# Sixteen of the 22 tiles of a down projection as seven block products, and one modulation part summed in the stage before

## The edit

For 16 of the 22 tiles (two groups of 8: tiles 6 to 13 and 14 to 21) each pair of column chunks is computed by seven block products over halves of tokens, columns and tiles. The other six tiles are multiplied directly, and the products of two of their four blocks come first in the pair. VectorE makes the differences of weights for each pair and group and, once, the sums of the hidden blocks. Modulation part (1, 0) is summed in the up projection, one tile every second step; its tiles and sums lie in ring slots 5 and 6, as the ring is now cut to four. The other parts' tiles go to `hT`, their sums to `hT`, `tmp` and `big`, and their loads and sums are spread anew.

```diff
+NARROW_0 = 4
...
+        SEVEN_BANK = {"y0": 0, "z": 1, "y1": 2, "x0": 3, "x1": 4, "w": 5}
+        SEVEN_INTO = {"p1": "x0", "b21": "x0", "t2": "x1", "t1": "y0", "t3": "w", "t4": "y1", "b22": "y0",
+                      "dx0": "x0", "dy0": "y0", "dz": "z", "dy1": "y1"}
+        def quarter(t):
+            return t.rearrange("p (k s) -> p k s", k=4)
+        DN_PLAN = 4 * [["dz", "dy1", "p1", "t2", "t3", "t1", "t4", "b21", "dx0", "dy0", "b22"]]
+        DN_NEEDS = {"t2": 1, "t1": 1, "t3": 2, "b22": 3}
+        DN_HS = [[quarter(wring[:, s + x // 2, D * (x % 2):D * (x % 2) + D]) for x in range(4)] for s in (4, 7)]
+        DN_WS = [wring[:, s, :].rearrange("p (t k n) -> p t k n", t=4, k=4) for s in (9, 10)]
...
+        UPW, UP_SUM = [wring[:, 5, 0:D], wring[:, 5, D:]], [wring[:, 6, 0:D], wring[:, 6, D:]]
         LATEW, LATE_SUM = [wring[:, 9, 0:D], wring[:, 9, D:], wring[:, 10, 0:D]], [wring[:, 11, 0:D], wring[:, 11, D:]]
-        ACC = [at_half[6:8], at_half[3:5], at_half[5:7], at_half[7:8], at_half[8:9], at_half[9:10],
-               LATE_SUM[0:1], LATE_SUM[1:2]]
...
+            def seven(tag, w, source, groups, direct, plan, needs, hs, ws_of, waits, hooks):
+                for p in range(4):
+                    names = [(name, g) for name in plan[p] for g in ([0] if name[0] == "d" else range(len(groups)))]
+                    into = [SEVEN_INTO[name] for name, g in names]
+                    held = {}
+                    for at, (name, g) in enumerate(names):
+                        if g == 0 and (p, name) in hooks:
+                            hooks[p, name]()
+                        what = "direct" if name[0] == "d" else g
+                        if what not in held:
+                            k0, k1 = direct if what == "direct" else (groups[g], groups[g] + 8)
+                            PAIR_SLOT[tag, p, what] = len(stream)
+                            held[what] = slot(colsrc(w, 256 * p, 256, k0, k1)).rearrange("p (k n) -> p k n", n=256)
+                        x = into[at]
+                        first, final = x not in into[:at], x not in into[at + 1:]
+                        if first:
+                            claim((tag, x, p), SEVEN_BANK[x])
+                        bk, fl = bank[SEVEN_BANK[x]][:, 0:S], bank_full[SEVEN_BANK[x]]
+                        if name[0] == "d":
+                            ks = range(direct[0], direct[1])
+                            n0, t0 = {"dx0": (0, 0), "dy0": (P, 0), "dz": (P, S), "dy1": (0, S)}[name]
+                            mats = [held[what][:, k - direct[0], n0:n0 + P] for k in ks]
+                            movs = [source[k][:, t0:t0 + S] for k in ks]
+                            touched = ks
+                        elif name in ("p1", "b21", "b22"):
+                            kh, n0 = {"p1": (0, 0), "b21": (4, 0), "b22": (4, P)}[name]
+                            mats = [held[what][:, kh + k, n0:n0 + P] for k in range(4)]
+                            touched = () if name == "b22" else range(groups[g] + kh, groups[g] + kh + 4)
+                            movs = [hs[g][3][:, k, :] for k in range(4)] if name == "b22" else \
+                                [source[k][:, 0:S] for k in touched]
+                        else:
+                            t = int(name[1]) - 1
+                            mats = [ws_of(p, g)[:, t, k, :] for k in range(4)]
+                            touched = range(groups[g] + 4, groups[g] + 8) if name == "t4" else ()
+                            movs = [source[k][:, S:T2] for k in touched] if name == "t4" else \
+                                [hs[g][t][:, k, :] for k in range(4)]
+                            pe.wait_ge(G(f"{tag}_ws"), len(groups) * p + g + 1)
+                        if p == 0 and name in needs:
+                            pe.wait_ge(G(f"{tag}_hs{g}"), needs[name])
+                        if name == "b21" and g == 0:
+                            pe.wait_ge(G(f"{tag}_p1_out"), p + 1)
+                        if x == "y0" and name != "t1" and (at == 0 or into[at - 1] != "y0"):
+                            pe.wait_ge(G(f"{tag}_p5_out"), p + 1)
+                        inc = fl if final else None
+                        if name in ("p1", "t1") and g == len(groups) - 1:
+                            inc = G(f"{tag}_{'p1' if name == 'p1' else 'p5'}")
+                        for i, (mat, mov) in enumerate(zip(mats, movs)):
+                            if p == 0 and touched:
+                                waits(touched[i])
+                            last = i == len(mats) - 1
+                            mm(bk, mat, mov, first and i == 0, final and last, inc if last else None)
+                        rest = [q for q, _ in names[at + 1:]]
+                        if name[0] == "d" and not any(q[0] == "d" for q in rest):
+                            done()
+                        if name[0] != "d" and g == len(groups) - 1 and name in ("b21", "b22", "p1") and not any(
+                                q in ("b21", "b22", "p1") for q in rest):
+                            for _ in groups:
+                                done()
+                    if (p, "end") in hooks:
+                        hooks[p, "end"]()
...
+                if l == 0:
+                    hooks = {(0, "dy1"): late, (0, "t2"): banks_read, (0, "dx0"): lambda: reduce(1, 0),
+                             (0, "end"): lambda: turn_rows(1, 0), (2, "dz"): lambda: reduce(1, 1),
+                             (2, "dx0"): middle, (2, "end"): third_done, (3, "dx0"): lambda: reduce(1, 4)}
+                    seven("dn0", ffn_w_down[0], [big[:, j, :] for j in range(FC)], [6, 14], (0, 6),
+                          DN_PLAN, DN_NEEDS, DN_HS, lambda p, g: DN_WS[g],
+                          lambda j: pe.wait_ge(G("st_act0"), j + 1), hooks)
+                else:
+                    contract(("dn", l), ffn_w_down[l], [big[:, j, 0:T] for j in range(FC)], T,
+                             lambda j: pe.wait_ge(G(f"st_act{l}"), j + 1), late, between)
                 ring_now[0] = RING
                 PAIR_SLOT["back", l] = len(places) - 1
-                for i in range(NARROW, RING):
+                for i in range(NARROW if l else NARROW_0, RING):
...
-            ring_now[0] = NARROW
+            ring_now[0] = NARROW_0
...
+            def copy_p1(tag, part, p):
+                act.wait_ge(G(f"{tag}_p1"), p + 1)
+                if p >= 2:
+                    freed(act, (tag, "x1", p - 2))
+                A(part[p % 2][0], bank[SEVEN_BANK["x0"]][:, 0:S], ACT.Copy).then_inc(G(f"{tag}_p1_out"), 1)
...
+            copy_p1("dn0", PART, 0)
+            take_rows(1, 0)
+            copy_p1("dn0", PART, 1)
+            take_rows(1, 1)
+            copy_p1("dn0", PART, 2)
+            take_rows(1, 2)
+            take_rows(1, 3)
+            copy_p1("dn0", PART, 3)
+            take_rows(1, 4)
...
+            def seven_weights(tag, p, g, dst, ready):
+                at, uses, last = places[PAIR_SLOT[tag, p, g]]
+                ws = wring[:, at, :].rearrange("p (k n) -> p k n", k=8)
+                b11, b12, b21, b22 = ws[:, 0:4, 0:P], ws[:, 0:4, P:], ws[:, 4:8, 0:P], ws[:, 4:8, P:]
+                t1, t2, t3, t4 = (dst[:, t] for t in range(4))
+                dve.wait_ge(w_full[at], 16 * (uses + 1))
+                ready()
+                link(TT(t1, b12, b11, SUB))
+                link(TT(t2, b22, t1, SUB))
+                TT(t3, b22, b12, SUB)
+                TT(t4, b21, t2, SUB).then_inc(G(f"{tag}_ws"), 1)
+            def seven_reads(tag, part, m, mod, p, names):
+                c0, c1 = 2 * p, 2 * p + 1
+                p1, q2, q3 = part[p % 2]
+                own = {x: bank[b][:, 0:S] for x, b in SEVEN_BANK.items()}
+                def onto(c, hf, y):
+                    x = xT[:, c, S * hf:S * hf + S]
+                    return STT(x, y, modv[:, m, 8 * mod + c, hf:hf + 1], x, MUL, ADD)
+                for name in names:
+                    if name == "q2":
+                        dve.wait_ge(G(f"{tag}_p1_out"), p + 1)
+                        full(dve, (tag, "x1", p))
+                        release(TT(q2, own["x1"], p1, ADD), (tag, "x1", p))
+                        freed(dve, (tag, "x1", p))
+                        link(onto(c1, 0, q2))
+                    elif name == "p5":
+                        dve.wait_ge(G(f"{tag}_p5"), p + 1)
+                        onto(c1, 1, own["y0"]).then_inc(G(f"{tag}_p5_out"), 1)
+                        dve.wait_ge(G(f"{tag}_p5_out"), p + 1)
+                    elif name == "q3":
+                        full(dve, (tag, "w", p))
+                        release(TT(q3, own["w"], q2, ADD), (tag, "w", p))
+                        freed(dve, (tag, "w", p))
+                        onto(c0, 1, q3)
+                        link(onto(c1, 1, q3))
+                    else:
+                        c, hf = {"x0": (c0, 0), "y0": (c1, 0), "z": (c1, 1), "y1": (c0, 1)}[name]
```

(129 more changed lines are left out.)

## The program it belongs to

```python
# h: (512, 1024) normed and modulated; gate_f, and the shifts, scales and gates of the next layers, come from mod_w
up  = h @ ffn_w_up[0]                   # (512, 2 * 2816)
act = silu(conv3(up[:, :2816])) * up[:, 2816:]
x   = x + gate_f * (act @ ffn_w_down[0])   # 2816 = 22 tiles of 128 into 1024 = 8 chunks of 128
mod = silu(c) @ mod_w[1] + mod_b[1]     # 6 parts of 1024; parts 0 to 4 are summed around this stage
```

## Where the time went without the edit

| what | value |
|---|---|
| time, median of 3 (range) | 2291.59 us (2290.49 to 2292.53) |
| span of the profiled execution | 2292.2 us |
| TensorE busy | 2207.0 us (96%) |
| VectorE busy | 791.6 us (35%) |
| ScalarE busy | 372.1 us (16%) |
| chain that ended last | TensorE 80%, DMA 11% |

### Its profile

How to read it: one execution, slowest core, us unless ns; L and a number is a source line. 1 busy time by engine, 2 the same in 40 slices (tenths; PEclk the granted TensorE clock), 3 DMA queues, 4 the chain that set the end, 5 groups by cost and what they waited for, 6 DMA issues and landing times.

```text
span 2292.2 us, 34118 instructions
## 1 busy us (share of the span) xinstructions
PE 2207.0 (96%) x11074; PEld 1266.3 (55%) x11075; DVE 791.6 (35%) x1723; ACT 372.1 (16%) x850; POOL 362.0 (16%) x2322
## 2 busy tenths in 40 slices
PE   6999999999999999999999999999999899999987
PEld 3464458888644688998888533333333233333323
DVE  1133655555571435874115322121112112111212
ACT  3222212111000322220224211000001000000001
POOL 0000020000001000000000033343333233333332
PEclk9999999999999999999999999999999999999999
DMA  9721242222485706558851499899899989989997
GB/s 380 257 73 57 90 149 92 87 79 88 162 254 175 255 3 204 173 165 291 269 186 68 184 411 422 353 422 422 361 419 422 421 358 422 422 356 422 422 422 301
DMA packets 196207, 602.77 MB, mean 263 GB/s; under 512 B 11042, under 2 KB 128034, under 8 KB 146850
## 3 DMA queue, kind: packets, MB, share of 16 engines
q1 hardware_dynamic: 193296, 598.64, 68.2%
q10 hardware_dynamic: 2834, 3.06, 0.4%
HBM read 600.62 MB, written 1.05 MB: 262 GB/s over the span
## 4 chain that ended last, share of the span: by engine, by line
PE 80%; DMA 11%; SPq 4%; DVE 2%; ACT 1%; issue 1%; POOL 0%; ACTq 0%; DVEq 0%; POOLq 0%
PE bank L372 52%; PE bank L929 27%; DMA wring<-in_w_gu 10%; SPq L2309 4%; DMA wring<-in_ev_w_in 1%; ACT big L1158 1%; DVE wring L1584 1%; PE bank L1018 1%; DVE hT L1584 0%; ACT tmp L1158 0%; PE bank L1011 0%; PE bank L680 0%; DVE big L1590 0%; POOL hT L2272 0%; PE bank L474 0%
## 5 line engine op out<-in xcount | busy, mean ns | idle before, releaser
L929 PE MATMUL bank<-wring,big 128*64 128x512 f32 x3456 | 773.4, 596 | 42.2 <-DMA wring<-in_w_gu 33.2
L929 PEld LDWEIGHTS bank<-wring,big 128*64 128x64 f32 x3456 | 234.9, 137 | 530.2 <-issue 410.0
L372 PE MATMUL bank<-hT,wring 128*128 128x256 f32 (+2 forms) x1888 | 452.9, 394 | 5.6 <-ACT hT L1158 3.0
L372 PEld LDWEIGHTS bank<-hT,wring 128*128 128x128 f32 x1888 | 321.6, 192 | 119.6 <-issue 88.8
L372 PE MATMUL bank<-big,wring 128*128 128x256 f32 (+1 forms) x1096 | 341.8, 473 | 0.0
L2295 POOL COPY big<-hT 128x8 f32 x2240 | 312.9, 201 | 108.8 <-issue 108.8
L372 PEld LDWEIGHTS bank<-big,wring 128*128 128x128 f32 x1096 | 207.5, 190 | 130.3 <-issue 114.0
L372 PE MATMUL bank<-wring 128*128 128x256 f32 (+1 forms) x1408 | 246.0, 328 | 2.0 <-DVE wring L1584 1.9
L372 PEld LDWEIGHTS bank<-wring 128*128 128x128 f32 x1408 | 216.0, 191 | 21.4 <-DVE wring L1584 2.6
L1158 ACT ACTIVATE big<-bank 128x256 f32<-128x256 f32 (+3 forms) x240 | 89.9, 390 | 753.3 <-PE bank L1011 385.1
L1587 DVE TENSOR_SCALAR big<-bank 128x512 f32<-128x512 f32 (+1 forms) x74 | 50.2, 678 | 446.5 <-PE bank L929 445.0
(11 more groups left out here) (169 smaller groups left out, 1222.1 us busy)
## 6 DMA issues: line engine op xcount, KB each, us to landing
wring<-in_w_gu SPq DMA_DIRECT2D x256, 1024.0 KB, 19.0
wring<-in_w_down SPq DMA_DIRECT2D x128, 1024.0 KB, 18.8
wring<-in_ffn_w_up SPq DMA_DIRECT2D x44, 1024.0 KB, 5.1
wring<-in_mod_w SPq DMA_DIRECT2D x24, 1024.0 KB, 14.9
wring<-in_mod_w SPq DMA_DIRECT2D x48, 512.0 KB, 4.5
wring<-in_ffn_w_down SPq DMA_DIRECT2D x16, 1024.0 KB, 5.3
wring<-in_w_ada SPq DMA_DIRECT2D x16, 1024.0 KB, 5.2
wring<-in_w_in SPq DMA_DIRECT2D x14, 1024.0 KB, 11.9
```

Of the source, the lines that this page charges most:

```text
L372: ins = pe.matmul(o, l, r, start=start, stop=stop, skip_group_check=True)
L929: ins = pe.matmul(o, l, r, start=start, stop=stop, skip_group_check=True)
```

## Measured

Slower: a run takes 1.6% more time than it did.

The changed kernel takes 2328.64 us (median of four runs, 2324.69 to 2332.42) against 2291.79 us before: a ratio of 1.0158, interval 1.0143 to 1.0172, or 37 us slower. The prediction was 2284 us.

A forecast was written before the change was run, and what follows sets the result against it. The prediction took TensorE to set the pace where the change acts: 2291.6 us, less 14 for shorter products, plus 6.5 for waits in the stage, at its entry and after it, gives 2284 us, range 2277 to 2292.

The forecast's parts named there:

- About 14 us off TensorE: Up and down products: for 16 tiles, 448 short records (95.9 us) replace 256 long ones (110.7 us), all on the path.
- I expect 3 us of TensorE waiting there: Down stage: TensorE waits 3 us because reads releasing a bank stand behind accumulations that wait for modulation loads.
- strongest way to a slower kernel: Four pairs: TensorE waits some 5 us each for bank reads or late weights, 20 us, 2298 us; slower chance 0.11.
- busy share, up to 31.4 us in 40: Down stage: VectorE is busy up to 31.4 us in 40, beside modulation loads at about 2 us a tile.
- 1.5 us at the entry: Entry of the down stage: TensorE waits 1.5 us for the first weight differences.
- 2 us after the stage: Behind the down stage: 2 us, as with four slots two of four modulation loads start only when last products release theirs.

## Review

### Why the prediction was wrong

The main cause of the slowdown: VectorE's reads, which must be done before TensorE can go on in a bank, were placed behind modulation sums whose tiles had not arrived. In the down stage TensorE waited 20.3 us for three such reads. With only VectorE's order and the places of the tile loads altered, all loads and sums kept, the kernel took 2301.3 us instead of 2328.6; before the change it took 2291.8.

- **"About 14 us off TensorE."** Right in kind, 2.7 us too large. Undisturbed, the stage keeps TensorE busy for 146.8 us against 158.1 before, a gain of 11.3 us. The prediction priced a long record at 432 ns and a short one at 214. In the trace 88 long records take 37.87 us (430 ns) and the 160 short ones of an undisturbed pair 34.9 us (218 ns). At these prices the 640 short records of the stage, 139.5 us, take 11.9 us less than the 352 long ones, 151.4 us, where the prediction's two sums (110.7 and 95.9 us) differ by 14.8.
- **"I expect 3 us of TensorE waiting there."** The step that failed most. The stage held 24.8 us of waits: 20.3 for reads, 3.9 for late weights, 0.6 for a small result. Another 4.5 us went to a lower clock after the waits (TensorE busy 151.4 us against 146.9 with the reads moved and the norm's order restored). The prediction had the mechanism, even as its strongest way to a slower kernel at 20 us, but gave a slower kernel a chance of 0.11. That the three waits add up to 20.3 us is luck: it had priced four waits of 5 us, one in each pair, and they were 11.4, 3.2 and 5.7 us in two pairs. What it set down of VectorE was a busy share, up to 31.4 us in 40, and the rate of the tiles; it did not follow VectorE's order against the time at which TensorE needs each read. Thirteen tiles stood ahead of the second pair's reads. At the 2 us a tile that the trace before showed, they need 26 us. In the trace after, they start 11.6 us into the pair, once the weight differences are made, and TensorE needs the bank 30.7 us into it. That alone makes the reads some 7 us late; the trace has 11.4 us of waiting, as the tiles took 27.2 us and the read that TensorE needed was the last of four, 3.3 us from the start of the first to TensorE's going on. The Trainium skill says in "TensorE: Matmul & The Clock Gate", section "Architectural detail: the array is 16× 32×32, not 1× 128×128", that VectorE's queue is strictly first in, first out. The trace agrees: the reads began at 681.73 us, right behind the thirteenth tile's sum, though TensorE had stood still since 673.6.
- **The loading queue closed a circle.** One tile was queued behind weights that could only load once TensorE had gone on, and TensorE was waiting for VectorE. VectorE stood idle for 11.85 us on that tile. The prediction did not follow this. The Trainium skill, in "DMA: Bandwidth & Descriptors", section "Anatomy of one DMA — SWDGE (gpsimd) path", says that DMA engines wait on no semaphore and the issuing sequencer waits before dispatch. The trace agrees here for the queue of SyncE: the tile's load was issued 0.42 us after the weights' load, which had waited for its slot.
- **That VectorE had too much to do**, a rival explanation, fell: with the 32 tiles neither loaded nor waited for and the same sums made (93.6 us of VectorE work in the stage, as in the changed kernel), the waits for reads fell to 1.5 us. That four weight slots were too few for the stage fell too: with every load kept and only the orders altered, TensorE waited there for late weights for 2.8 us, and for no read.
- **"1.5 us at the entry" for the first weight differences.** Not there: TensorE ran through the first pair without a wait.
- **Left out: the norm before the up projection, 8.9 us.** With four slots, taken by four loads of modulation weights, the first up weights are issued 30 us later than before. VectorE makes their differences before it scales for the norm, so the norm waited 10.6 us for weights it does not use. With only these two swapped the kernel took 2319.7 us instead of 2328.6. The prediction looked at the ring of four behind the stage, and not at its beginning.
- **"2 us after the stage."** Right mechanism, size 7.6 us: 28.4 us from the norm to the end of the next projection against 20.8. TensorE waits 4.0 us for the two late modulation loads and 1.1 us for the projection's weights queued behind them (0.4 us of waits before), and it is busy for 23.4 us instead of 20.4, at a granted clock of 0.88 instead of 1.00. The prediction had no term for the clock. With VectorE's order corrected at the norm and in the stage the kernel was at 2294.7 us, level with before, and this stretch took 29.5 us; with two of the four modulation loads left out as well it took 21.7 us, and the router began 7.7 us earlier, of which some 7 us belong to the loads.

Together: 24.8 of waits and 4.5 of clock, less 11.3 of products, give the stage's 18; with 8.8 at the norm and 7.6 behind the stage that is 34.4 of the 36.9 us between the two profiled executions. The other 2.5 us lie in products that the change does not touch, shortly before the router (1.0 us, granted clock 0.93 against 0.95 in that stretch) and behind it (16 records took 5.4 us instead of 3.9); in the other profiled executions these 16 take 3.9 us, and why they took longer here is not shown.

### What to carry to other kernels

When an engine off the critical path also frees buffers for the one on it, its busy share says little: write down its instructions in order, put the arrival of each input beside them, and see when the read that frees the buffer comes up. Where loads share one in-order queue, check for every load that waits on a slot what is queued behind it and who needs that to release the slot. A smaller ring has to be followed from the point where it shrinks to the point where it is full again, and not only through the stage it was shrunk for.

### What the runs showed of the hardware

The granted clock fell after waits. After the 11.4 us wait, twelve records from 685.00 to 689.30 us took 358 ns each, and after the 5.7 us wait twelve took 408 ns, against 218 ns otherwise; the windows around them show clocks of 0.64 and 0.55, so part of them ran at the lower level of 1.2 GHz. After the 3.2 us wait the windows show 1.00 and twenty records took 229 ns. The idle time of a wait is not its whole price. Nor does the length of the wait alone settle it: ahead of the up projection, behind 64 records on 32 columns of weights and two on 128, the first 16 records took 6.56 us (410 ns each, clock 0.55) after a wait of 2.97 us in the kernel before, and 6.57 us after 12.97 us in the changed one.

The windows of the changed kernel (length, TensorE's busy time and records, clock, DMA share, GB/s):

```profile
684.00:690.00 6.00, 5.00 (x16) 0.64 0.00 0
690.00:700.00 10.00, 6.85 (x43) 1.00 0.75 263
700.00:710.00 10.00, 7.96 (x36) 1.00 0.50 158
735.00:740.00 5.00, 5.00 (x13) 0.55 0.00 0
```
